# Hybrid decoder step: the fourth activation sum in place and later, another VectorE order ahead of the third column pair, transposes and halves in the tail

### What does this kernel compute?

```python
h2 = x * (1 + sc2) + sh2
ua, ub = jnp.split(h2 @ w_up, 2, axis=-1)          # 2 x 2816 columns
uc, ffn_conv_new = causal_dwconv(ua, ffn_conv_prev, w_ffn_conv, b_ffn_conv)   # width 3
ffn = (jax.nn.gelu(uc) * ub) @ w_down
x = layer_norm(DN_ALPHA * x + g2 * ffn, ln2_g, ln2_b)
```

### What was edited?

Four edits. The fourth sum t4 is built over the low part of the activation quarter that it replaces (`acts_lo`), no longer in `g_buf`; its first step therefore waits for the product A21 of pair 1. Its second step, its cast on ScalarE and its low part on VectorE are moved into pair 2: the step behind the gate of pair 1 and the first half of pair 2, the cast behind the second snapshot, the low part behind the four down blocks. In VectorE's queue ahead of pair 2 the subtraction of S1 and the low part of t1 now stand before the convolution of pair 1. In pair 21 TensorE does the first row tile's transposes before the product A22, no longer after it. The last row tile's down product, statistics, scaling and store are done in two halves of 512 columns.

```diff
@@ -66,6 +66,9 @@
         ident = sb("ident", [P, P])
         acts_hi = sb("acts_hi", [P, KT, TOK], F32R)
 
+        stR = ExitStack()
+        acts_raw = stR.enter_context(nc.sbuf_tensor("acts_raw", [P, KT, TOK], F32))
+        stR.close()
         acts_lo = sb("acts_lo", [P, KT, TOK], F32R)
         modT = sb("modT", [P, 6 * KT, NC])
         NVA = 6 * KT + 4 * LT + 4 * LT + 2 * KT
@@ -231,7 +234,7 @@
         t_raw = st9.enter_context(nc.sbuf_tensor("t_raw", [P, 3, HK, HT], F32))
         g_raw = st9.enter_context(nc.sbuf_tensor("g_raw", [P, 2, 2, TOK], F32))
         st9.close()
-        t4_raw = g_raw[:, 1].rearrange("p a n -> p (a n)").rearrange("p (k n) -> p k n", k=HK)
+        t4_raw = acts_raw[:, 0:HK, HT:TOK]
         ub0 = g_raw[:, 0, 1]
         s_blocks = misc[:, 0:2 * HK * P].rearrange("p (a k n) -> p a k n", a=2, k=HK)
         wq_hi = w_hi[:].rearrange("p a (h k) n -> p (a h) k n", h=2)
@@ -853,18 +856,19 @@
                 dst = o["p_ffn_conv"][0, 0, r] if r < 2 else o["s_ffn_conv"][0, r - 2, 1]
                 at, half = r % 5 * FT, r // 5
                 sp.dma_start(dst.rearrange("(f p) -> f p", p=P), ffn_rows[at:at + FT, half]).then_inc(y_fs, 16)
-            for n, tt in enumerate(YORDER):
-                if n < LAST_Y:
-                    sp.wait_ge(y_o, n + 1)
-                else:
-                    sp.wait_ge(y_z, n - LAST_Y + 1)
+            for n, tt in enumerate(YORDER[:LAST_Y]):
+                sp.wait_ge(y_o, n + 1)
                 if tt < TT:
                     sp.dma_start(y_rows_d[:, tt], y_tile[n % NY]).then_inc(y_s[n % NY], 16)
                 else:
                     sp.dma_start(o["y_sample"][:, 0], y_tile[n % NY][0:NB]).then_inc(y_s[n % NY], 16)
+            for c in range(2):
+                half = slice(512 * c, 512 * c + 512)
+                sp.wait_ge(y_z, c + 1)
+                sp.dma_start(y_rows_d[:, YORDER[-1], half], y_tile[LAST_Y % NY][:, half]).then_inc(y_s[LAST_Y % NY], 16)
 
             for n in range(NY):
-                sp.wait_ge(y_s[n], 16 * len(YORDER[n::NY]))
+                sp.wait_ge(y_s[n], 16 * (len(YORDER[n::NY]) + (n == LAST_Y % NY)))
             sp.wait_ge(y_fs, 16 * (2 + NB))
             sp.wait_ge(s_lr, 64)
             sp.wait_ge(s_cc, 32)
@@ -1622,25 +1626,26 @@
             mix(t2, t2, t1, ALU.subtract)
             gate(0)
             ahead(1, "A11")
+            dve.wait_ge(u_pm, DONE[1, "A21"])
             mix(t4_raw, b21[0], t2, ALU.subtract)
             t_sub(3, 1)
             ahead(1, "A12")
             ahead(1, "A21")
+            ahead(1, "A22")
+            t_sub(3, 0)
             conv(1)
-            t_sub(3, 0)
-            mix(t4_raw, t4_raw, b21[1], ALU.add)
-            ahead(1, "A22")
             t_sub(3, 2)
 
             for p in range(2, FT):
                 ahead(p, "A11")
+                if p == 2:
+                    gate(1)
                 first_half(p)
                 ahead(p, "A12")
+                if p > 2:
+                    gate(p - 1)
                 if p == 2:
-                    dve.wait_ge(t_c, 4)
-                    V.tensor_tensor(acts_lo[:, 0:HK, HT:TOK], t4_raw, acts_hi[:, 0:HK, HT:TOK].bitcast(F32), ALU.subtract).then_inc(t_s, 1)
-                    dve.wait_ge(t_s, 4)
-                gate(p - 1)
+                    mix(t4_raw, t4_raw, b21[1], ALU.add)
                 ahead(p, "S2")
                 second_half(p, "S1", "c")
                 if p == FT - 1:
@@ -1659,6 +1664,9 @@
                         for j in range(4):
                             down_add(p, j)
                             ahead(p, "D%d" % j)
+                    if p == 2:
+                        dve.wait_ge(t_c, 4)
+                        V.tensor_tensor(acts_lo[:, 0:HK, HT:TOK], t4_raw, acts_hi[:, 0:HK, HT:TOK].bitcast(F32), ALU.subtract).then_inc(t_s, 1)
                     second_half(p, "S4", "d")
                     ahead(p, "S4")
                     conv(p)
@@ -1678,8 +1686,8 @@
 
                 rows = P if YORDER[n] < TT else NB
                 bank, y, st = y2_flat(n)[0:rows], y_tile[n % NY][0:rows], ln_st[0:rows, n % 2]
-                dve.wait_ge(y_t, n + 1)
                 for c in range(2):
+                    dve.wait_ge(y_t, n + 1 + (c if n >= LAST_Y else 0))
                     last = V.bn_stats(st[:, 6 * c:6 * c + 6], bank[:, 512 * c:512 * c + 512])
                 last.then_inc(y_d, 1)
                 dve.wait_ge(y_d, 4 * n + 1)
@@ -1698,7 +1706,9 @@
                 if n >= LAST_Y:
                     dve.wait_ge(y_d, 4 * n + 4)
                     dve.wait_ge(y_g, n + 1)
-                    V.scalar_tensor_tensor(out=y, in0=y, scalar=st[:, 15:16], in1=ln2b, op0=ALU.mult, op1=ALU.add).then_inc(y_z, 1)
+                    for c in range(2):
+                        half = slice(512 * c, 512 * c + 512)
+                        V.scalar_tensor_tensor(out=y[:, half], in0=y[:, half], scalar=st[:, 15:16], in1=ln2b[:, half], op0=ALU.mult, op1=ALU.add).then_inc(y_z, 1)
 
             for n in range(len(YORDER)):
                 if n == PRE_Y:
@@ -2168,15 +2178,15 @@
             ahead(1, "A21")
             whole(2)
             ahead(1, "A22")
-            act.wait_ge(t_v, 8)
-            act.wait_ge(u_pm, DONE[1, "A21"])
-            A.activation(acts_hi[:, 0:HK, HT:TOK], t4_raw, ACT.Copy).then_inc(t_c, 1)
             for p in range(2, FT):
                 snap(p, 0)
                 ahead(p, "A11")
                 gelu(p - 1)
                 ahead(p, "A12")
                 snap(p, 1)
+                if p == 2:
+                    act.wait_ge(t_v, 8)
+                    A.activation(acts_hi[:, 0:HK, HT:TOK], t4_raw, ACT.Copy).then_inc(t_c, 1)
                 ahead(p, "S2")
                 ahead(p, "S1")
                 if p == FT - 1:
@@ -2696,6 +2706,13 @@
             pe.wait_ge(p0_c, 2 * NJ)
             whole("A21", "Xd")
             whole("A22", "Xd")
+            def tile_rows(at):
+
+                bank, cols = y2_bank(at), tile_cols(YSEQ[at])
+                for f in range(KT):
+                    nc.tensor.matmul(bank[:, f // 4, f % 4 * P:f % 4 * P + P], resT[:, f, cols], ident[:],
+                                     start=f % 4 == 0, stop=f % 4 == 3, is_transpose=True, skip_group_check=True)
+
             def gate_rows():
 
                 pe.wait_ge(v_c, VC(FT - 1, 1))
@@ -2742,28 +2759,22 @@
                 if p < FT - 1:
                     pe.wait_ge(v_g, p)
                     product(p, "S4", "d", True)
+                if p == FT - 1:
+                    pe.wait_ge(v_c, VC(FT - 1, 3))
+                    tile_rows(0)
                 pe.wait_ge(a_sn, 3 * (p - 1) + 3)
                 pe.wait_ge(t_s, 4)
                 product(p, "A22", "X", False)
 
-            def tile_rows(at):
-
-                bank, cols = y2_bank(at), tile_cols(YSEQ[at])
-                for f in range(KT):
-                    nc.tensor.matmul(bank[:, f // 4, f % 4 * P:f % 4 * P + P], resT[:, f, cols], ident[:],
-                                     start=f % 4 == 0, stop=f % 4 == 3, is_transpose=True, skip_group_check=True)
-
-            def tile_down(at, k):
+            def tile_down(at, k, hs=range(2)):
 
                 bank, cols = y2_bank(at), tile_cols(YSEQ[at])
                 for w, x in ((wq_hi, 0), (wq_lo, 0), (wq_hi, 1)):
-                    for h in range(2):
+                    for h in hs:
                         last = nc.tensor.matmul(bank[:, h], g_buf[:, k, x, cols], w[:, Q[FT, "D%d" % (2 * k + h)] % 4].rearrange("p k n -> p (k n)"),
                                                 start=False, stop=k == 1 and x == 1, skip_group_check=True)
                 return last
 
-            pe.wait_ge(v_c, VC(FT - 1, 3))
-            tile_rows(0)
             pe.wait_ge(u_l, FT - 1)
             pe.wait_ge(w_s, Q[FT, "D1"] + 1)
             tile_down(0, 0)
@@ -2799,7 +2810,11 @@
                     continue
                 tile_rows(at)
                 tile_down(at, 0)
-                tile_down(at, 1).then_inc(y_t, 1)
+                if at < len(YSEQ) - 1:
+                    tile_down(at, 1).then_inc(y_t, 1)
+                else:
+                    for h in range(2):
+                        tile_down(at, 1, range(h, h + 1)).then_inc(y_t, 1)
 
 
 _INS = ["x_prompt", "x_sample", "cache_fox_k", "cache_fox_v", "cache_fox_logf", "cache_sb_k", "cache_sb_v",
```

### Where does the old version spend its time?

How to read it: one execution, slowest core, us unless ns; L and a number is a source line. 1 busy time by engine, 2 the same in 40 slices (tenths; PEclk the granted TensorE clock), 3 DMA queues, 4 the chain that set the end, 5 groups by cost and what they waited for, 6 DMA issues and landing times.

```text
span 1487.8 us, 28319 instructions
## 1 busy us (share of the span) xinstructions
PE 1425.5 (96%) x11020; PEld 1268.9 (85%) x11020; DVE 1007.6 (68%) x1721; ACT 530.4 (36%) x1004; POOL 188.5 (13%) x192
## 2 busy tenths in 40 slices
PE   5999999999999999899997999999999999999997
PEld 3868887676566787699996999999999999999996
DVE  3306798896466655864689777676777767777777
ACT  2212344354454574724453222231322313122232
POOL 0333000000000000002212111120211212111105
PEclk8899999799999999999998999999999999999998
DMA  9866756654873011541121112111112111112112
GB/s 339 286 212 187 240 177 183 188 168 144 265 243 112 22 51 37 192 129 44 29 60 54 30 57 65 50 50 37 57 42 66 45 50 58 29 57 65 50 33 115
DMA packets 167738, 160.64 MB, mean 108 GB/s; under 512 B 12411, under 2 KB 146403, under 8 KB 167600
## 3 DMA queue, kind: packets, MB, share of 16 engines
q1 hardware_dynamic: 134994, 141.15, 30.2%
q10 hardware_dynamic: 30566, 17.50, 4.0%
q0 software_dynamic: 2048, 0.20, 0.2%
HBM read 142.25 MB, written 13.79 MB: 105 GB/s over the span
## 4 chain that ended last, share of the span: by engine, by line
PE 82%; DVE 10%; issue 4%; ACT 3%; DMA 1%; SPq 0%; POOL 0%; ACTq 0%; DVEq 0%
PE ps L2650 26%; PE ps L2675 16%; PE ps L2294 15%; PE ps L2497 6%; PE ps L2355 3%; PE ps L2395 2%; PE ps L2377 2%; PE ps L2761 2%; PE ps L2409 1%; DVE k_page L1021 1%; PE ps L2217 1%; DVE pr L1090 1%; DVE t_raw L1475 1%; DMA w_ada<-in_w_ada 1%; PE ps L2223 1%
## 5 line engine op out<-in xcount | busy, mean ns | idle before, releaser
L2675 PE MATMUL ps<-g_buf,w_hi 128*128 128x258 f32 x1280 | 207.2, 284 | 2.0 <-DVE smp_acc L1608 2.0
L2294 PE MATMUL ps<-acts_hi,w_hi 128*128 128x344 f32 (+1 forms) x552 | 184.4, 334 | 1.9 <-DVE w_lo L976 0.9
L2675 PEld LDWEIGHTS ps<-g_buf,w_hi 128*128 128x128 f32 x1280 | 177.0, 190 | 3.3 <-DVE smp_acc L1608 2.2
L2105 ACT ACTIVATE w_hi<-w_raw 128x512 fp32r<-128x512 f32 x144 | 90.6, 629 | 249.1 <-PE ps L2675 202.7
L2294 PE MATMUL ps<-acts_hi,w_lo 128*128 128x344 f32 (+1 forms) x552 | 177.7, 322 | 0.0
L2294 PE MATMUL ps<-acts_lo,w_hi 128*128 128x344 f32 (+1 forms) x552 | 177.5, 322 | 0.0
L1606 DVE SCALAR_TENSOR_TENSOR resT<-ps,modT,resT 128x512 f32<-128x512 f32 x160 | 120.2, 751 | 74.3 <-PE ps L2675 73.4
L1516 DVE TENSOR_TENSOR w_lo<-w_raw,w_hi 128x512 fp32r<-128x512 f32 x144 | 117.4, 815 | 24.1 <-ACT w_hi L2105 24.0
L2650 PE MATMUL ps<-acts_hi,w_hi 128*128 128x258 f32 x640 | 129.6, 284 | 1.4 <-ACT u_b L2128 0.8
L2675 PE MATMUL ps<-g_buf,w_lo 128*128 128x258 f32 x640 | 129.7, 284 | 0.0
L2650 PE MATMUL ps<-acts_hi,w_lo 128*128 128x258 f32 x640 | 129.4, 284 | 0.0
(11 more groups left out here) (370 smaller groups left out, 2903.6 us busy)
## 6 DMA issues: line engine op xcount, KB each, us to landing
w_ada<-in_w_ada SPq DMA_DIRECT2D x12, 2048.0 KB, 8.9
w_raw<-in_w_up SPq DMA_DIRECT2D x44, 512.0 KB, 5.1
k_page<-in_cache_fox_k SPq DMA_DIRECT2D x64, 192.0 KB, 3.1
k_page<-in_cache_sb_k SPq DMA_DIRECT2D x64, 192.0 KB, 2.9
k_page<-in_cache_fox_v SPq DMA_DIRECT2D x64, 192.0 KB, 2.8
k_page<-in_cache_sb_v SPq DMA_DIRECT2D x64, 192.0 KB, 3.5
w_raw<-in_w_down SPq DMA_DIRECT2D x40, 256.0 KB, 2.9
w_raw<-in_w_in ACTq DMA_DIRECT2D x15, 512.0 KB, 6.1
```

The costliest lines, as they stand in the source:

```text
L2105: A.activation(wq_hi[:, Q[p, name] % 4], raw_of(p, name), ACT.Copy).then_inc(w_c, 1)
L2294: last = nc.tensor.matmul(bank[0:cols, 0:CH], w[:, n % 2, k, 0:cols], a[:, k, c * CH:(c + 1) * CH], start=k == 0 and w is w_hi and a is ac ...
L2675: last = nc.tensor.matmul(bank[:, c], w[:, k, cols], g_buf[:, k, n, at_:at_ + QC], start=k == 0 and w is hi and n == 0, stop=k == 1 and w ...
```

### How fast was the old version?

| | before |
|---|---|
| median of 3 runs | 1485.64 us (1485.45 to 1488.73) |
| the profiled execution's own time | 1489.35 us, span 1487.8 us |
| TensorE matmul busy | 1425.5 us, 96% |
| VectorE busy | 1007.6 us, 68% |
| ScalarE busy | 530.4 us, 36% |
| chain that ended last | PE 82%, DVE 10%, issue 4%, ACT 3% |
| TensorE's waits for `u_p` (L2128), longest | 9.1 us in all, once |
| one VectorE sum over 128x2064 (L1475) | 2.30 us |
| VectorE's low part of t4 (L1641) | 3.38 us |
| last VectorE instruction of the tail (L1701) | starts 1483.06, 1.46 us |

### What was predicted before the run?

Around the third pair the in-order queues of VectorE and ScalarE hold the matrix engine. Sum: -0.7 (third unit) + 2.4 (low clock) + 1.0 (A22) - 1.2 (tail) = +1.5 us, so 1487.1 us, range 1482.5 to 1490.5.

### What happened to the run time?

Change in run time: +0.29%.

With the change the kernel took 1489.80 us (median of 20 runs, 1483.88 to 1495.42), against 1485.45 us before (20 runs, 1477.34 to 1489.47): ratio 1.0029, 95% interval 1.0016 to 1.0043, so 2.4 to 6.4 us slower. The sign is clear, the size is not: single runs of one kernel lie up to 12 us apart.

The account below looks back on a forecast made before the run.

Parts of the forecast that it names:

- forecast of no change: Whole kernel: 1487.1 us, within 0.3% of before; chance of within 0.75, faster 0.15, slower 0.10.
- The gap before S2 goes away: Third pair: A11's bank can be copied at once, so S2 follows A12 without the 9.12 us idle time.
- most of this comes back at S3 and at the third unit: Third pair: most of the gap before S2 moves rather than vanishes, because VectorE's work is only reordered.
- The third unit 0.7 us sooner: Down blocks of the third pair: third unit starts near 818.5 us instead of 819.22, 0.7 us gained.
- VectorE's time up to there: Before the third down unit: sums 2.30, convolution about 4.9, gate 3.2 us, so S3 starts near 802 us.
- from S3 to the end of t4's second step: Third pair: S3 starts near 802 us, VectorE does t4's second step until about 810.
- from there to the third unit: After t4's second step, about 810 us: casts and one eviction, then the third down unit near 818.5.
- The low clock costs 2.4 us: Behind the last wait, at the third down unit: some 8 us idle brings the low clock, 2.4 us lost.
- A22 held back by 1 us: Third pair: t4's low part, now behind the evictions, delays A22 by about 1 us.
- The tail gains 1.2 us: End of the kernel: filled snapshot wait and halved last tile together save 1.2 us.
- The row transposes: End of the kernel: they fill a 0.75 us wait for the snapshot.
- The halves: Last row tile: halving saves about 0.5 us of statistics and store.

### Why the kernel became slower by about 4 us, and where the forecast of no change was short

The forecast was 1487.1 us, 1.5 us above before, with a range from 1482.5 to 1490.5. The kernel took 1489.80 us against 1485.45 (2.4 to 6.4 us more by the interval): inside the range, near its upper end, and just inside the 0.3% that the forecast called no change. The mechanism held; two terms were wrong in size, and two errors in one of them partly cancelled.

**The main cause.** The change moved a wait of TensorE instead of removing it, and put the low clock that follows a wait behind the last long wait of the pair, where it cost 2.2 us. From A12 of pair 2 to A11 of pair 3 the kernel took 54.6 us before and 58.6 after. In it the down blocks run in units of twelve matmuls, and the third unit waits for VectorE's first eviction. Two orders hold it up. The cast of t4 now stands ahead of the cast of weight block D1 in ScalarE's queue; D1's subtraction on VectorE, D3's load behind it and the first eviction all wait for it, and TensorE stands still for 7.4 us before the third unit. With that cast alone moved behind D3's, the third unit came 2.8 us sooner and the stretch fell from 58.6 to 55.5 us. In VectorE's queue the subtraction of S1 now stands ahead of the convolution of pair 1; with the convolution alone put back ahead, the third unit came 1.3 us sooner and the stretch was 56.4 us. With both put back the third unit came 4.0 us sooner, the sum of the two, and the stretch was 54.8 us, as before the change.

**The gap before S2 goes away: right.** S2 follows A12 at once where it waited 9.1 us. The forecast that most of this comes back at S3 and at the third unit was right too: 5.2 and 7.4 us.

**The third unit 0.7 us sooner: wrong, it came 0.6 us later** (29.05 instead of 28.44 us after A12). The step that failed is VectorE's time up to there: it was summed from durations of the kernel before, as if the reordering left them as they were. But S1's subtraction, now earlier, releases GpSimd's sums for the next pair earlier. The subtraction itself and the convolution then run beside sums: the convolution took 6.8 us where the forecast put 4.9, as read before (a step of 3 columns alone 1.23 instead of 0.22), and the subtraction cost 1.1 us more than usual. Together that is 3.0 us, and S3 came near 805 on the clock of the run before, not 802. Luck made the miss smaller: from S3 to the end of t4's second step the forecast allowed 8 us, and it took 6.5. The rest, from there to the third unit, was right: 8.5 forecast, 8.4 measured.

**The low clock costs 2.4 us: right, 2.2 measured.** From the third unit to S4 the matmuls took 22.6 instead of 20.4 us, with a granted clock of 0.51 for the first 5.2 us. That the idle time makes it was shown by filling the wait with 52 matmuls whose results nothing reads: the unit started as late as ever, the clock stayed at 1.00, and from there to A22 it took 24.3 instead of 26.5 us. A shorter wait did not bring the clock back: with both orders put back the wait was 3.25 us, and the slow pace behind it still lasted some 5 us.

**A22 held back by 1 us: right, 1.1** (S4 to A22 3.94 instead of 2.88 us). t4's low part now stands behind the evictions and ends 0.1 us before A22 starts. All six kernels with the new order show this idle time of 0.9 us, the two without it do not; no run put the low part alone back.

**The tail gains 1.2 us: 0.8.** The row transposes fill the wait before A22 of the last pair and gain 0.8 us: the first row tile's down product starts 6.1 us later than before where A22 started 6.9 later. The halves gained nothing, where 0.5 was forecast. Against the last tile's transposes its statistics start 0.35 us sooner, but the scaling in halves takes 1.96 us instead of 1.46, its first half, of 512 columns, 1.30 us, while GpSimd still adds the bias of the tile before it. With the tail's edits alone the kernel took 0.9997 of the time before (0.9975 to 1.0019), which is too coarse for 0.8 us.

Summed, the stages give +3.9 - 0.8 = +3.1 us, the forecast +1.5. The remaining 1.2 us to the difference of the medians lie inside the interval and are not explained by a stage.

### What carries over to other kernels?

A wait that is taken from one place in in-order queues can reappear at the next instruction that needs the delayed work, as 12.6 us of waiting did here for 11.1: follow the moved instruction, and everything queued behind it on its engine, to the next point where the matrix engine waits, before counting the old wait as gain. Count as well where the matrix engine's slow restart falls: here, ahead of another wait, by the trace, it delayed nothing, and behind the last one it cost its full 2.2 us. When VectorE's order changes, look at what GpSimd does at the same time: here durations read beside other neighbours were 3.0 us off.

### What was not expected of the hardware?

A VectorE step of 3 columns took 1.23 us instead of 0.22 behind a GpSimd sum: its own size did not matter, only what it stood behind. A GpSimd sum that takes 1.3 us for most later pairs lasted 4.44 us beside a VectorE step of 2.31 us and the three short steps behind it.

The tail varies by itself. From S3 of the last pair to the end the whole change took 51.0 us; the same tail code in the kernel with the convolution first took 47.9, and with the tail's edits alone 49.5. So the 0.8 us above is not read from such sums alone, but from the rows around A22. The view by windows of the first row tile behind the samples' 32 matmuls of 8 columns, first with the whole change, then with the convolution first:

```profile
1464.00:1470.30 6.30, 6.30 (x22) 5.26 (x23) 3.10 (x8) 1.80 (x3) 4.80 (x3) 0.56 0.41 166
```

```profile
1453.50:1460.00 6.50, 6.50 (x35) 5.29 (x34) 5.63 (x14) 2.21 (x4) 4.76 (x2) 1.00 0.47 187
```

Behind those small matmuls the clock is at 0.56 in one run and at 1.00 in the other, and the two tails differ by 3.2 us, as much as the change itself. What decides it was not tried; it is probably one reason why runs of one kernel scatter so widely here.
